# Per-channel constants loaded as contiguous rows and transposed on TensorE

**Profiler page.** The page is one execution under the profiler, slowest core; times in us unless marked ns, Lnnn a source line. Parts: engine busy times, 40 slices in busy tenths (PEclk is TensorE's granted clock), DMA queues, the critical chain, the costliest instruction groups (busy, mean ns, idle before and its releaser), DMA issues. The chain is left out here.

```text
span 1364.3 us, 42990 instructions; the slowest of 8 cores (1355.2 to 1364.3 us)
## 1 busy us (share of the span) xinstructions
PE 1154.6 (85%) x16704; PEld 998.8 (73%) x16704; DVE 863.8 (63%) x1429; ACT 801.4 (59%) x1637; POOL 319.2 (23%) x698
## 2 busy tenths in 40 slices
PE   2313998999998999989999989999995499999995
PEld 2313998999998999989999989999995144444442
DVE  0052676666776666776676766667764167777776
ACT  1033676677766677765777766777753155555554
POOL 7000222222222223222222222222221022323231
PEclk9656999999999999999999999999997699999998
DMA  9999400010000010000110000100000935544441
GB/s 139 137 175 122 75 26 25 27 48 26 25 26 25 30 44 26 26 25 26 40 34 25 26 25 25 49 25 26 25 10 21 301 109 174 177 175 173 172 170 78
DMA packets 56518, 99.41 MB, mean 73 GB/s; under 512 B 16896, under 2 KB 31232, under 8 KB 56064
## 3 DMA queue, kind: packets, MB, share of 16 engines
q1 hardware_dynamic: 39392, 77.65, 18.1%
q0 software_dynamic: 16928, 19.01, 10.4%
HBM read 90.48 MB, written 29.88 MB: 88 GB/s over the span
## 5 line engine op out<-in xcount | busy, mean ns | idle before, releaser
L391 PE MATMUL ps<-hT,w_in_sb 128*128 128x128 bf16 x10240 | 597.1, 221 | 34.1 <-DMA w_in_sb<-w_in 18.2
L391 PEld LDWEIGHTS ps<-hT,w_in_sb 128*128 128x128 bf16 x10240 | 583.9, 99 | 43.3 <-issue 40.3
L622 PE MATMUL ps<-yaT,w_pl_sb 128*128 128x128 bf16 x2048 | 126.3, 220 | 55.0 <-DVE yaT L580 55.0
L622 PEld LDWEIGHTS ps<-yaT,w_pl_sb 128*128 128x128 bf16 x2048 | 117.8, 98 | 59.5 <-issue 59.5
L382 ACT ACTIVATE hT<-tp 128x1024 bf16<-128x1024 bf16 x32 | 32.8, 1024 | 218.8 <-PE tp L377 218.8
L576 POOL COPY carry<-e 128x1 f32<-128x1 f32 x256 | 90.0, 351 | 236.8 <-DVE e L572 225.2
L734 PE MATMUL ps<-w_out_sb,mIn 128*128 128x512 bf16 x512 | 119.1, 387 | 26.8 <-DMA mIn<-m_scr 26.5
L548 POOL TENSOR_SCALAR e<-e 128x1024 f32<-128x1024 f32 x32 | 34.3, 1073 | 434.0 <-ACT e L546 434.0
L784 PE MATMUL ps<-w_pg_sb,x1nT 128*128 128x512 bf16 x512 | 120.9, 379 | 2.5 <-DVE th L801 1.4
L734 PEld LDWEIGHTS ps<-w_out_sb,mIn 128*128 128x128 bf16 x512 | 48.9, 99 | 84.2 <-issue 32.3
L537 DVE SCALAR_TENSOR_TENSOR za<-thr,cst 128x1024 f32<-128x1024 f32 x32 | 39.2, 1226 | 101.1 <-ACT thr L526 101.1
(11 more groups left out here) (102 smaller groups left out, 1751.6 us busy)
## 6 DMA issues: line engine op xcount, KB each, us to landing
xin<-x SPq DMA_DIRECT2D x32, 512.0 KB, 4.3
xr<-x SPq DMA_DIRECT2D x32, 512.0 KB, 3.8
y<-xr SPq DMA_DIRECT2D x32, 512.0 KB, 2.6
w_in_sb<-w_in POOLq DMA_DIRECT2D x10, 1024.0 KB, 47.7
m_scr<-mT SPq DMA_DIRECT2D x32, 256.0 KB, 2.2
mIn<-m_scr SPq DMA_DIRECT2D x32, 256.0 KB, 4.0
pin<-p SPq DMA_DIRECT2D x32, 128.0 KB, 3.9
w_pl_sb<-w_proj_lru POOLq DMA_DIRECT2D x1, 2048.0 KB, 102.3
```

What stands on the lines that cost most here:

```text
L391: ins = e.matmul(ps[bk][:, q * 128:(q + 1) * 128], lhsT=w_in[:, k, col0 + q * 128:col0 + (q + 1) * 128], rhs=hT[b][:, k, :], start=(k == 0 ...
L622: ins = e.matmul(ps[ba_][:, q * 128:(q + 1) * 128], lhsT=w_pl[:, k, o * 128:(o + 1) * 128], rhs=yaT[b][:, k, :], start=(k == 0), stop=(k = ...
```

**Old kernel.**

| | us |
|---|---|
| time, median of 2 runs | 1393.83 (1365.62 to 1422.04) |
| the profiled execution's own time | 1365.89 |
| its span, slowest core | 1364.3 (all cores: 1355.2 to 1364.3) |
| TensorE matmuls busy | 1154.6 (85%) |
| VectorE busy | 863.8 (63%) |
| ScalarE busy | 801.4 (59%) |
| GpSimd busy | 319.2 (23%) |

**Computes.**

```python
h = rmsnorm(x, norm_g)                        # x: 16 x 2048 x 1024
xa, ga, xb, gb, ma, mb = split(h @ w_in)      # w_in: 1024 x 5120
xa = causal_depthwise_conv(xa, conv_w, conv_b)
ya = rg_lru(xa, w_a, b_a, w_x, b_x, lam) * silu(ga)
yb = multiscale_pool(xb, pool_w, pool_scale) * silu(gb)
merged = sigmoid(ma) * (ya @ w_proj_lru) + sigmoid(mb) * (yb @ w_proj_pool)
x = x + merged @ w_out
x = x + sigmoid(rmsnorm(x, ple_g) @ w_ple_gate) * (p @ w_ple_proj)
return rmsnorm(x, final_g)
```

**Change tried.** The six constants that the stages read as columns are loaded into two working tiles not yet in use, `e2` and `za`, as rows of 128 channels. TensorE transposes them into one PSUM bank, and VectorE copies 68 columns to `cst`. The columns of `norm_g` and `ple_norm_g`, which nothing reads, are no longer loaded. The place in the program is the same: after the first tile's transposes and before its projections.

```diff
-        CALL = [("cst", n) for n in ("cw", "cb", "ba", "bx", "lam", "psc", "g1", "g2")]
-        def const_setup():
-            S.dma("sp", "cst", [], [("cst", "cw")],
-                  lambda e: e.dma_start(out=cst[:, CW:CW + 32].rearrange("p (t c) -> p t c", t=4),
-                                        in_=conv_w_d.rearrange("t (c p) -> p t c", p=128),
-                                        allow_slow_non_contiguous=True))
-            cload("cb", vec8(conv_b_d), CB, 8)
-            cload("ba", vec8(lru_b_a_d), BA, 8)
...
-            cload("g1", vec8(norm_g_d), G1, 8)
-            cload("g2", vec8(ple_g_d), G2, 8)
+        CALL = [("cst", n) for n in ("cw", "cb", "ba", "bx", "lam", "psc")]
+        def const_setup(E2, ZA, IDF, PS):
+            S.dma("sp", "cstA", [], [("e2",)],
+                  lambda e: e.dma_start(out=E2[0:8, 0:4, :], in_=conv_w_d.rearrange("t (c p) -> c t p", p=128)))
+            for sl, src in ((4, conv_b_d), (5, lru_b_a_d), (6, lru_b_x_d), (7, lam_d)):
+                S.dma("sp", "cstA", [], [("e2",)],
+                      lambda e, sl=sl, src=src: e.dma_start(out=E2[0:8, sl, :], in_=src.rearrange("(c p) -> c p", p=128)))
+            S.dma("sp", "cstA", [], [("za",)],
+                  lambda e: e.dma_start(out=ZA[0:4, 0, :], in_=pool_scale_d.rearrange("(c p) -> c p", p=128)))
...
+            bk = nbank()
+            def ftr(e):
+                for sl in range(8):
+                    e.transpose(PS[bk][:, sl * 8:(sl + 1) * 8], E2[0:8, sl, :], IDF[0:8, 0:8])
+                return e.transpose(PS[bk][:, 64:68], ZA[0:4, 0, :], IDF[0:4, 0:4])
+            S.op("pe", [("e2",), ("za",), ("identf",)], [("ps", bk)], ftr)
+            S.op("dve", [("ps", bk)], [("cst", n) for n in ("cw", "cb", "ba", "bx", "lam", "psc")],
+                 lambda e: e.tensor_copy(out=cst[:, 0:68], in_=PS[bk][:, 0:68]))
...
-                const_setup()
+                const_setup(e2, za, identf, ps)
```

More of the change, by code:

```diff
@@ L219, in build_program @@
         S.op("pool", [], [("cst", "mh")], lambda e: e.memset(cst[:, MH:MH + 1], -0.5))
-        CALL = [("cst", n) for n in ("cw", "cb", "ba", "bx", "lam", "psc", "g1", "g2")]
-        def const_setup():
-            S.dma("sp", "cst", [], [("cst", "cw")],
-                  lambda e: e.dma_start(out=cst[:, CW:CW + 32].rearrange("p (t c) -> p t c", t=4),
-                                        in_=conv_w_d.rearrange("t (c p) -> p t c", p=128),
-                                        allow_slow_non_contiguous=True))
-            cload("cb", vec8(conv_b_d), CB, 8)
-            cload("ba", vec8(lru_b_a_d), BA, 8)
-            cload("bx", vec8(lru_b_x_d), BX, 8)
-            cload("lam", vec8(lam_d), LAM, 8)
-            cload("psc", vec8(pool_scale_d), PSC, 4)
-            cload("g1", vec8(norm_g_d), G1, 8)
-            cload("g2", vec8(ple_g_d), G2, 8)
[L233 to L236, removed]
+        CALL = [("cst", n) for n in ("cw", "cb", "ba", "bx", "lam", "psc")]
@@ new lines, in const_setup @@
+        def const_setup(E2, ZA, IDF, PS):
+            stg = lambda sl: E2[0:8, sl, :]
+            S.dma("sp", "cstA", [], [("e2",)],
[5 more added lines that the diff above has]
+                  lambda e: e.dma_start(out=ZA[0:4, 0, :], in_=pool_scale_d.rearrange("(c p) -> c p", p=128)))
+            tokA = ("cstA", S.cnt["cstA"])
+            S.lastw[("e2",)] = tokA
+            S.lastw[("za",)] = tokA
+            bk = nbank()
[6 more added lines that the diff above has]
+                 lambda e: e.tensor_copy(out=cst[:, 0:68], in_=PS[bk][:, 0:68]))
```

**After the run.** Faster: a run takes 0.88% less time than it did.

| | before | after |
|---|---|---|
| time, median | 1366.92 us (8 runs) | 1354.57 us (9 runs) |
| ratio | | 0.9912, 95% interval 0.9900 to 0.9923 |
| profiled execution's own time | 1365.89 | 1355.07 |
| span, slowest core (all cores) | 1364.3 (1355.2 to 1364.3) | 1353.5 (1343.6 to 1353.5) |

The kernel is 0.9% faster, some 12 us.

A forecast was written before the change was run, and what follows sets the result against it. The prediction took the landing of pw_sb, TensorE's second wait, to decide when the next tile starts. It took a 9 us gain, between 2.4 and 14 us: 1366 - 9 = 1357 us, range 1347 to 1366 us.

The forecast's parts named there:

- The 31.8 us wait: First tile: TensorE's 31.80 us wait for diagonal conv weights should vanish, but TensorE then waits longer for pw_sb.
- the forecast 62 us: First tile: with the constants landed before the first projection ends, the convolution follows at about 62 us instead of 93.3.
- The size, 9 us: Whole kernel: gain from pw_sb landing sooner, taken as 9 us between 2.4 and about 14 us.
- The upper bound: Until 124 us: hardware queue's 16.9% of engine time, 21 us if all went to weights; about 14 us as ceiling.
- The lower one, 2.4 us: DMA rates: 145 GB/s with strided loads running, 151 GB/s afterwards; 4% of 59 us, or 2.4 us.
- the end move by as much as the pool weights land sooner: Kernel end: moves only by as much as pw_sb lands sooner; stage two and the other 31 tiles unchanged.
- the 2 us named: Before the first projection: nine added transposes and one copy cost under 2 us, inside the wait for weights.

**Why the prediction was right.**

**The main cause.** In the kernel before, the constants came as 10,752 single four-byte elements beside the weights, on the same 16 DMA engines. Without them the weight queue ran faster, and the pool branch's weights, for which TensorE waits before it can start the second tile, were used at 105.6 us instead of 119.8 (mean of the cores). The kernel's time fell from 1366.92 to 1354.57 us, ratio 0.9912. Two experiments show that it is this and not the earlier convolution. With the convolution held back to 90.7 us and no strided load, two runs took 1355.81 and 1357.35 us. With two thirds of the strided elements put back into a tile that nothing reads, and the convolution still at 56 us, the second tile could start only 8.9 us later than in the kernel after. The kernel with them put back took 1362.2 to 1365.5 us in the four of nine runs whose cores all kept a granted clock of 0.954 or more; in the other five some cores were at 0.94 and it took 1375 to 1380 us.

**The 31.8 us wait is removed but not kept: right.** In the kernel before TensorE waited 31.80 us for the diagonal convolution weights, built from the constants. The prediction said that this wait would go and that TensorE would wait longer for the pool weights instead. That wait grew from 21.12 to 45.61 us. The convolution came even earlier than the forecast 62 us, at 54.26 us, since the w_in blocks also landed sooner (median 41.6 us from issue, 47.7 before).

**The size, 9 us, was low.** The forecast was 1357 us, the measured time 1354.57. The 9 us of gain were picked between two bounds, 2.4 and 14 us, and not worked out, so that the time came within 3 us is in part luck. The upper bound was meant as the DMA engines' time that the strided packets hold, cut down from 21 us to "about 14" without a sum. The profile after gives the sum: the hardware queue's share fell by 10.3 points of 124 us, 12.8 us. The mean landing moved by 14.2 us, so 14 was nearly right and no ceiling. The lower one, 2.4 us, was the mis-sized term. It compared 145 GB/s while the strided loads ran with 151 GB/s afterwards, as if the later stretch showed the rate that the earlier one would have without them. The profile after shows otherwise: the earlier stretch went to 166 GB/s, and the later one, where no strided load ran in either kernel, was at 137. The later stretch is no measure for the earlier one: in the kernel before it ran at 170 GB/s until 108 us and at 118 from there on, and the 151 is the mean of the two. The Trainium skill, "DMA: Bandwidth & Descriptors", section "Queues, rings and completion order", says that each DMA engine takes turns between the queues that have work, and drains a whole packet, typically some 9 to 17 descriptors, before it switches. (A packet of the profile is a smaller thing: the strided loads show about one for each element.) The traces agree in so far as the two queues share the engines and the cost isn't in the bytes: 10,768 fewer packets of the profile, with 0.01 MB fewer bytes, moved the landing by 14.2 us. How the turns were taken can't be seen in them.

**Not all of the 14.2 us reached the end.** The prediction let the end move by as much as the pool weights land sooner. At the last tile of stage one 10.9 us were left (1022.8 to 1011.9), and 9.4 in the mean span of the profiled runs (1358.9 to 1349.5). More than half of the loss is in one place: from the first tile's pool-weights matmul to the second's the kernel before takes 32.2 us and the kernel after 34.8. In that stretch TensorE's pauses that the profile puts down to "issue" grew from 2.5 to 4.85 us in the mean of the cores. They stand where the weight queue still fills the DMA engines (share about 1.0). With the convolution held back they are as long, 5.0 us, so the early convolution isn't their cause; that they belong with the full DMA engines was not tested.

**The added transposes cost more than the 2 us named, and it didn't matter.** They were to fit into a wait for weights. They take 1.2 us, but TensorE stood idle for 10 us ahead of them, until the constants were there. (The profile puts this idle time down to GpSimd's fills of another constant tile, on which the transposes do not depend. On core 0 the transposes start at 27.93 us, on the slowest at 31.56, while the fills end at about 32 us on both.) The sync engine's waits in the kernel after show where the constants were:

```profile
SPq L102 <- DMA e<-conv_w: 6.5, 1, 6.5
SPq L102 <- DMA e<-lru_b_a: 5.0, 1, 5.0
SPq L102 <- DMA e<-conv_b: 5.0, 1, 5.0
SPq L102 <- DMA e<-lru_b_x: 4.7, 1, 4.7
```

The contiguous loads share one tile and one name in the kernel's bookkeeping, so each waits until the one before has landed, about 5 us apiece, and the last is issued at 25 us. This holds the first projection from 22.7 us, when its input is ready, to 32.6. The slack ahead of the pool weights, 45 us, covers it.

**What to carry to other kernels.**

When a wait early in an in-order stream is removed, look for the next wait of the same engine before the gain is booked: here 31.8 us became 24.5 us more of the next wait, and only the DMA time set free counted. Price many tiny packets by the share of engine time that their queue holds, not by their bytes (12.8 us by the shares here, 14.2 us measured), and don't take the rate without them from another stretch that moves other data. A load that nobody waits for still delays the loads behind it in its own queue and those beside it on the same engines.

**What the runs showed that was not expected.**

- A load's place in the sync queue can matter more than its bandwidth. With all eight strided loads put back ahead of the second tile's x, that tile arrived at about 136 us and the kernel took 1388.18 us, 20 us more than the kernel before measured beside it (1368.0), in which the same loads stand at the start of the queue.
- Loading the 128 KB of pool weights ahead of the last w_in blocks brought the kernel before from 1368.0 us to 1354.31 us, about as much as the whole change, and both together gave 1339.20 us.
- With only the two loads dropped that nothing reads, the first convolution started 16.8 us earlier (75.7 against 92.5 us, mean of the cores) and the time stayed the same within its interval (ratio 0.9963 to 1.0011).
- The time from the first tile's pool-weights matmul to the last tile's is not constant: 903.0 us before, 906.3 after, 907.2 in the kernel after with the convolution held back. A start that moves up while weights are still arriving gives some of it back.
